# Holding the weight transfers until the first rows of x have landed, in a hybrid decoder layer

**Trace summary.** The page is one execution under the profiler, slowest core; times in us unless marked ns, Lnnn a source line. Parts: engine busy times, 40 slices in busy tenths (PEclk is TensorE's granted clock), DMA queues, the critical chain, the costliest instruction groups (busy, mean ns, idle before and its releaser), DMA issues.

```text
span 996.2 us, 23116 instructions; the slowest of 8 cores (983.3 to 996.2 us)
## 1 busy us (share of the span) xinstructions
PE 863.6 (87%) x6384; PEld 584.2 (59%) x6384; DVE 770.6 (77%) x1308; ACT 685.5 (69%) x1349; POOL 594.1 (60%) x887
## 2 busy tenths in 40 slices
PE   0028577999999999999999999999999999999976
PEld 0025345575757576666757575757666575758552
DVE  0124374779897998988898989899898889798976
ACT  2015475585967878696969697887869696868773
POOL 4025353557675766667576766675766757676733
PEclk9998797999999999999999999999999999999998
DMA  9975958333324150514233241415051433325122
GB/s 185 187 105 131 183 72 167 102 80 101 87 75 113 30 132 28 139 49 114 74 101 86 80 107 58 129 30 133 27 140 48 112 76 101 86 75 113 33 72 83
DMA packets 117147, 95.72 MB, mean 96 GB/s; under 512 B 98080, under 2 KB 98464, under 8 KB 117024
## 3 DMA queue, kind: packets, MB, share of 16 engines
q1 hardware_dynamic: 111504, 79.04, 30.9%
q0 software_dynamic: 5520, 15.21, 9.4%
HBM read 69.06 MB, written 16.78 MB: 86 GB/s over the span
## 4 chain that ended last, share of the span: by engine, by line
PE 43%; DVE 17%; issue 13%; DMA 11%; ACT 10%; POOL 3%; SPq 2%; DVEq 1%; ACTq 1%; POOLq 0%
PE pb L257 18%; PE pb L406 12%; DVE Lm L987 5%; DMA ht<-hb 5%; PE pb L276 5%; DMA XGB<-xgb 2%; DVE Lm L981 2%; DVE CUM L1017 2%; ACT La L653 2%; DMA PT<-PR 1%; DMA KTK<-KD 1%; ACT L737 1%; ACT Lm L666 1%; DMA xl<-x 1%; ACT Lm L671 1%
## 5 line engine op out<-in xcount | busy, mean ns | idle before, releaser
L257 PE MATMUL pb<-ht,W 128*128 128x256 bf16 x3584 | 420.2, 276 | 6.7 <-DMA ht<-hb 6.5
L257 PEld LDWEIGHTS pb<-ht,W 128*128 128x128 bf16 x3584 | 350.9, 99 | 66.9 <-issue 12.9
L406 PE MATMUL pb<-W,SG 128*128 128x512 bf16 x960 | 215.1, 379 | 4.2 <-DVE QD L1038 3.1
L406 PEld LDWEIGHTS pb<-W,SG 128*128 128x128 bf16 x960 | 92.5, 98 | 112.2 <-issue 9.6
L1397 POOL TENSOR_TENSOR SG<-Lm,SG 128x512 bf16<-128x512 f32 x64 | 92.0, 1438 | 90.3 <-DVE Lm L987 63.0
L1342 POOL TENSOR_SCALAR Lu<-lur,PV 128x256 f32<-128x256 f32 x128 | 107.4, 843 | 56.5 <-ACT lur L633 29.2
L611 ACT ACTIVATE SQ<-xl 128x1024 bf16<-128x1024 f32 x64 | 67.7, 1057 | 80.2 <-DVE xl L1127 65.8
L276 PE MATMUL pb<-W,ht 128*128 128x512 bf16 x512 | 119.5, 381 | 1.8 <-DVE Z L1010 1.8
L1348 POOL TENSOR_TENSOR Lu<-Lu,lt 128x256 f32<-128x256 f32 x128 | 106.5, 851 | 0.0
L987 DVE TENSOR_TENSOR_SCAN Lm<-La,HST,Lm 128x256 f32<-128x256 f32 x120 | 104.9, 922 | 0.0
L705 ACT ACTIVATE PR<-pb,NM 128x256 bf16<-128x256 f32 x128 | 59.6, 474 | 38.3 <-DVE NM L1091 37.8
(11 more groups left out here) (123 smaller groups left out, 1415.3 us busy)
## 6 DMA issues: line engine op xcount, KB each, us to landing
xl<-x SPq DMA_DIRECT2D x64, 512.0 KB, 4.0
out<-xl SPq DMA_DIRECT2D x32, 512.0 KB, 2.6
W<-w_in POOLq DMA_DIRECT2D x18, 512.0 KB, 13.3
W<-w_out POOLq DMA_DIRECT2D x3, 1024.0 KB, 16.3
W<-w_mem_kv POOLq DMA_DIRECT2D x2, 1024.0 KB, 22.3
xl<-mem SPq DMA_DIRECT2D x2, 512.0 KB, 8.3
FGB<-w_out SPq DMA_DIRECT2D x2, 512.0 KB, 8.8
xl<-w_out SPq DMA_DIRECT2D x2, 512.0 KB, 12.6
```

Source lines behind the costliest of these rows:

```text
L257: m = e.matmul(out=PB[b][0:width, off:off + T], lhsT=w1(dc, col, width), rhs=HT[t % 2][:, dc, :], start=(dc == 0), stop=(dc == 7))
L406: m = e.matmul(out=PB[b][:, :], lhsT=SG[:, fc, j * 128:(j + 1) * 128], rhs=W2[:, fc, nh * 512:(nh + 1) * 512], start=(n == 0), stop=(n == 15))
```

**Old kernel.**

| what | value |
|---|---|
| time, median of 3 (range) | 997.69 us (997.15 to 999.18) |
| the profiled execution's own time | 997.75 us |
| its span, slowest core (all cores) | 996.2 us (983.3 to 996.2) |
| TensorE matmul busy | 863.6 us, 87% |
| VectorE, ScalarE, GpSimd busy | 77%, 69%, 60% |
| chain that ended last: PE, VectorE, issue, DMA | 43%, 17%, 13%, 11% |
| w_in pieces, GpSimd's queue | 18 of 512 KB |
| x pieces, SP's queue | 64 of 512 KB |

**Computes.**

```python
h = rms_norm(x, norm_g[l])
proj = h @ w_in[l]
u_lru, q_gla, k_gla, v_gla, g_lr, q_xa, gate = jnp.split(proj, split_points, axis=-1)
u = causal_depthwise_conv(u_lru, conv_w[l], conv_b[l])
y_lru = rg_lru(u, lru_w_a[l], lru_b_a[l], lru_w_i[l], lru_b_i[l], lru_lambda[l])
y_gla = gla(q_gla, k_gla, v_gla, g_lr, gla_w_g2[l], gla_b_g[l], gla_norm_g[l])
mem_n = rms_norm(mem, mem_norm_g[l])
y_xa = memory_cross_attention(q_xa, mem_n, w_mem_kv[l])
y = jnp.concatenate([y_lru, y_gla, y_xa], axis=-1) * jax.nn.silu(gate)
x = x + y @ w_out[l]
...
return rms_norm(x, final_norm_g)
```

**Change tried.** GpSimd's first weight transfer waits for the scales XGB and for both halves of x of tile 0; the two `rstd` of tile 0 move ahead of the weight transfers in its list. SP's list of first loads gets another order: constants, first half of x, XGB, second half of x, small gate weights, first memory half, memory scales.

```diff
             def load_w1(g, h):
+                if g == 0 and h == 0:
+                    e.wait_ge(ld_xg, 16)
+                    for j in range(NSUB):
+                        e.wait_ge(*x_loaded(("A", 0, j)))
                 e.dma_start(out=W1[:, g, 4 * h:4 * h + 4, :], in_=win_d[:, g * 4096 + h * 2048:g * 4096 + (h + 1) * 2048].rearrange("p (c n) -> p c n", c=4)).then_inc(ld_w1[g], 16)
...
+            rstd("A", 0, 0)
+            rstd("A", 0, 1)
             load_w1(0, 0)
             load_w1(0, 1)
             load_w1(1, 0)
             load_w1(1, 1)
-            rstd("A", 0, 0)
             mem_rstd(0)
-            rstd("A", 0, 1)
             load_gates()
...
+            load_consts()
             load_x(("A", 0, 0))
-            load_mem(0)
-            load_consts()
+            load_xg()
             load_x(("A", 0, 1))
             load_wg()
-            load_xg()
+            load_mem(0)
             load_mg()
```

**Estimate beforehand.** The prediction took TensorE's wait for tile 0's transposed rows as the bound: first transpose 14 us earlier, transposes slower, first matmul 11 us earlier, all kept; 997.7 - 11 gives 986.7, predicted 987 us, range 981 to 994.

**Outcome.** The edit saved 0.84% of the run time.

| | before | after |
|---|---|---|
| time, median | 998.43 us (997.15 to 1005.43, 8 runs) | 991.43 us (987.71 to 994.38, 8 runs) |
| ratio to before, with 95% interval | | 0.9916 [0.9888, 0.9944] |
| profiled execution, its time and span of the slowest core | 997.75 us, 996.2 us | 994.38 us, 992.8 us |
| spans of the 8 cores, mean | 991.7 us | 986.0 us |
| first matmul, mean of the 8 cores | 58.4 us | 42.3 us |

The kernel is 0.84% faster. The times of the last three lines are read from the timeline of every core and averaged over the cores. They hold the question of this study: TensorE starts 16 us earlier on average, but at tile 1's rows only 6 us of that are left, and 6 to 7 us are left at the output projection and at the end.

The account below looks back on a forecast made before the run.

Parts of the forecast that it names:

- The first loads: SP's loads up to the second x, about 1.9 MB: alone at 191 GB/s they take 10 us; first transpose 14 us earlier.
- The transposes: Tile 0's transposes at the start: 34 to 35 us in place of 31.7, since all weights now begin just as they do.
- the first matmul near 48.5: TensorE's start, after tile 0's transposes: 11 us earlier than the 59.75 us of before.
- this strand: Waits at the start: XGB scales, normalisation, tile 0's two transposes, first matmul; later loads were to move with it, 11 us.
- The strongest way to the other side: Start-up: small transpose packets finish only when the weight queue drains, weights 10 us late, about 1001 us; chance of slower 0.08.

**Why the prediction was right in the sum and wrong in a step.**

The time forecast was 987 us with a range of 981 to 994; measured were 991.43 us. The direction and the range held.

**The main cause of the gain.** In the kernel before, the DMA engines ran out of work between about 61 and 69 us: all transfers that had been issued were done, and the next ones (a weight group, and tile 1's rows behind the second half of the memory tokens) hang on TensorE's first products, which came at 60 to 67 us. From 59.3 to 75 us the engines moved 84 GB/s on the slowest core. With the change TensorE's first products come at 41 to 46 us, while the first weights are still flowing, so those transfers are in the queues before the engines run dry; they moved 218 GB/s in that stretch, and tile 1's rows landed near 75 in place of 82 us. These 6 to 7 us are what is left at the output projection (163.9 against 170.9 us) and at the end (7.0 us between the medians). Up to 75 us the engines moved 186 GB/s on the mean of the cores in place of 165; that is 1.5 MB more, or about 8 us at the higher rate (an estimate from these two figures).

**What the runs show of it.** The front of the kernel is set mainly by when bytes get through the DMA engines, and no longer by TensorE's start once that is early enough to keep them fed. The table has the means of the eight cores of each profiled execution, in us, and the measured ratio to the kernel before:

| kernel | first matmul | tile 1's second half reached | output projection begins | from there to the end | ratio |
|---|---|---|---|---|---|
| before | 58.4 | 82.0 | 170.9 | 820.8 | |
| new order of SP's loads alone | 52.6 | 81.2 | 167.9 | 821.1 | 1.0008 |
| hold alone, old order | 56.6 | 79.5 | 164.4 | 821.9 | 0.9933 |
| the change | 42.3 | 75.6 | 163.9 | 822.1 | 0.9916 |
| hold prolonged until the transposes landed | 25.9 | 77.9 | 165.3 | 821.6 | 0.9949 |
| the change without 2 MB of weights | 44.1 | 66.8 | 152.0 | 819.2 | 0.9781 |

From the output projection on all six take the same, within 3 us: what they gain, they have gained by then. With the hold alone the first matmul came only 2 us earlier than before, and the kernel took 993.47 us; with the hold prolonged it came 33 us earlier, and the kernel took 993.17 us. With 2 MB of weights left out of the changed kernel TensorE started 2 us later, and the kernel took 978.58 us. Over the 40 cores of the five executions that load all weights, the span goes with the beginning of the output projection (correlation 0.93) and with tile 1's rows (0.78), and hardly with the first matmul (0.22). Where TensorE starts too late to keep the engines fed, its start still counts: with the hold alone the two cores that started at 54.5 and 55.1 us reached tile 1's second half at 74.9 and 75.9 us, the three that started at 57.8 to 58.1 us at 82.8 to 83.0.

The changed kernel shows it within one execution, too: on core 3 the first matmul came at 54.01 us, 13 us after that of the other cores, tile 1's second half was reached 3 us after theirs and the output projection 2 us, and its span was 985.7 us against 986.0 us for the mean of all. Core 3 in the chain of waits:

```profile
14.50 1.32 SPq L1534
15.93 37.63 DMA ht<-hb
54.01 0.62 PE pb L311 x8
...
67.96 10.29 DMA xl<-x
```

**The steps, one by one.**
- The first loads were to land near 11 to 12 us and the first transpose to be issued near 13.5 us: right; 13.79 us was measured on the slowest core.
- The transposes, "I expect them to take 34 to 35 us", and the first matmul near 48.5: the wrong size. On the slowest core the first transpose went ahead of the weights and landed 6.6 us after its issue, the second took 24.45 us; the first matmul came at 40.48 us there, and at 39 to 42 us on seven cores. The forecast let the weights begin "just as they do", but the order of the two issues sorts the cores. On these seven cores the first transpose was issued 0.3 to 0.8 us ahead of the first weights. On core 3 it was issued 0.65 us behind them, and the pair was done at 53.6 us in place of 40.0. The moment by itself does not decide: core 1 issued its first transpose at 14.48 us, core 3 at 14.50, and their first matmuls came at 41.62 and 54.01 us. With the hold alone the weights were first on all eight cores, by 0.8 us, and the first matmul came at 54.5 to 58.1 us; in the changed kernel without 2 MB of weights they were first on two cores (47.5 and 47.7 us) and second on six (42.2 to 44.5 us).
- "Memory tokens, the next rows of x and later weights hang on this strand and move with it; little else in the kernel has slack to swallow the gain": this is the step that failed. The issues moved, the landings did not move by as much: the next rows were issued up to 21 us earlier (first half at 50.37 against 71.20 us) but landed only 8 to 10 us earlier on the slowest core, because the engines were still full of weights that had begun 11 us later. The forecast reckoned with TensorE's wait and not with the idle stretch of the DMA engines behind 61 us, although the profile before gave both.
- The two errors pull opposite ways: a start that was 16 us earlier in place of 11, and 6 to 7 us of it left in place of all. That the sum came out 4.4 us from the measured time is partly luck.
- The strongest way to the other side was that the engines are full until 59 us, the bytes stay the same, and TensorE still starts near 60, with the weights late. Its first half is the mechanism that limits the gain. It went wrong in that the transposes did not wait for the last weight (on seven cores they were done near 40 us, while the engines were full to 73), and in that it overlooked the idle stretch behind 61 us, which pays for the hold.

**Where the order of the loads comes in.** The new order without the hold was no faster than before (ratio 1.0008 [0.9977, 1.0038]), although TensorE started 6 us earlier. There GpSimd's old list waits for the first half of the memory tokens, which now lands late, and the engines idle for about 4 us before 32 us. With the hold, the order decides whether the first transpose goes ahead of the weights, and with that 14 us of TensorE's start (42.3 against 56.6 us). In time it is worth about 2 us, 991.43 against 993.47 us for the hold alone, and the intervals do not separate these.

**What stays open.** The landing of tile 1's rows alone does not carry the gain in every run. With the hold alone these rows were reached only 2.5 us earlier than before, yet the output projection began 6.5 us earlier, so 4 us came in between. From 80 to 165 us the mean granted TensorE clock of that kernel was 0.90 of full speed (2.4 GHz; a mean over its two levels, 1.2 and 2.4 GHz), against 0.87 in the kernel before and in the changed one; whether that brings the 4 us, or follows from a TensorE that waits less, was not tested. Why the cores of one execution end up to 12 us apart was not settled either: the changed kernel's slowest core began the output projection at 171.56 us, the others at 158.7 to 165.8.

The Trainium skill, page "DMA: Bandwidth & Descriptors", section "Issuing engines are not separate DMA queues", states that transfers from the scalar, sync and gpsimd engines run on the same 16 DMA engines and interleave. The traces agree: the second transpose of tile 0 took 3.07 us with no weights beside it and 24.45 to 40.80 us with them. The same page, section "Queues, rings and completion order", says that an engine alternates between the queues it has work for, a packet at a time. The trace agrees in its counts: from 27 to 57 us, on the changed kernel's slowest core, GpSimd's queue sent 1852 packets with 4.46 MB and SP's 1855 packets with 0.95 MB. So, in these 30 us, SP's small packets got as many turns as the weights' large ones and a fifth of their bytes. The counts are not equal everywhere: in the kernel before, over the same 30 us, they are 1828 and 2052.

**What to carry to other kernels.**

In a start-up that loads weights, look at the DMA engines' idle time before that of TensorE: in this kernel an earlier first matmul was worth only as much as it closed gaps in the transfers that everything later waits for. Put the small transfers that release further issues ahead of the bulk, make sure of that order (here a few tenths of a microsecond settled it), and let the bulk begin right behind them; holding it until they had landed brought nothing more. Once the engines did not run dry here, a still earlier start brought nothing, and fewer bytes did. Test it with a kernel that moves the start without moving the bytes, and one that drops bytes without moving the start.

**What the runs showed of the hardware.**

A transposing DMA of one 128x1024 bf16 tile took 3.07 us alone and up to 40.80 us beside GpSimd's weight transfers. The DMA view of 27 to 57 us, changed kernel, slowest core, splits the traffic by queue (packets, MB, share of the engines):

```profile
DMA packets 3708, 5.42 MB, mean 181 GB/s; under 512 B 1851, under 2 KB 1851, under 8 KB 3707
...
q0 software_dynamic: 1852, 4.46, 90.5%
q1 hardware_dynamic: 1855, 0.95, 19.2%
```

The two queues sent the same number of packets, but GpSimd's moved 4.46 MB (q0) and SP's 0.95 (q1): half of all packets are under 512 B. With the hold alone, the same 30 us of the slowest core show 1891 and 1892 packets:

```profile
q0 software_dynamic: 1891, 4.62, 94.4%
q1 hardware_dynamic: 1892, 0.61, 14.5%
```

Within one execution of the changed kernel, the first transpose was issued ahead of the first weights on seven cores and behind them on one. The second transpose then landed 22.9 to 24.8 us after its issue on the seven and 37.63 us on the one; with the hold alone, where the weights were first on all eight, 37.9 to 40.8 us.
